# Second block's mixer: decay scores by blocks of eight, the recurrence between the projections, the merge per token tile

## The diff under test

Inside each chunk of 32 tokens the scores are now split in blocks of eight. Only the pairs inside a block are made row by row (8 rows with 1024 to 128 elements a partition, not 32). Pairs of different blocks are made as ordinary products: for i = 1 to 3 the keys of all earlier blocks are scaled by exp(cum at the end of block i-1, minus cum), the queries of block i by exp(cum minus that same value), and a matmul joins them. The GpSimd part is gone; VectorE makes the products with queries and keys itself. Four `dif` buffers go round. The recurrence's chunks f and q are projected first, conv's a and g next; states and outputs stand between projections. ScalarE applies the gates' functions as it evicts and takes over half of several moves. The merge, its transposes and the output projection go by token tile.

TensorE's new order (its helpers hold the matmuls named above; `earlier_blocks` is new):

```diff
+        def earlier_blocks():
+            pe.wait_ge(S("second_scalar"), M2_ACT["kdt"])
+            for h in range(4):
+                for tt in range(TT):
+                    o = h % 2 * T + tt * P
+                    for i in range(3):
+                        t8 = slice(C8 * (i + 1), C8 * (i + 2))
+                        out_ = ps[:, 4 + h // 2, o:o + P].rearrange("p (c t) -> p c t", t=C32)[:, :, t8]
+                        q_ = q_off[:, h, tt * P:(tt + 1) * P].rearrange("p (c t) -> p c t", t=C32)[:, :, t8]
+                        last = pe.matmul(out_, k_off[i][:, h, tt * P:(tt + 1) * P], q_, start=True, stop=True)
...
+        for g in range(4):
+            projection(g)
+        for g in range(4, 8):
+            projection(g)
+            score_row(2 * g - 8)
+            score_row(2 * g - 7)
+        pe.wait_ge(S("second_vector"), M2_DVE["kq"])
+        turn_heads(kd)
+        projection(8)
+        earlier_blocks()
+        projection(9)
+        projection(10)
+        pe.wait_ge(S("in2_ev"), 10)
+        state(0)
+        state(1)
+        projection(11)
+        state(2)
+        state(3)
+        projection(12)
+        state(4)
+        state(5)
+        projection(13)
+        state(6)
+        output(0)
+        projection(14)
+        projection(15)
+        output(1)
+        pe.wait_ge(S("second_vector"), M2_DVE["conv"])
+        turn_heads(cT)
+        projection(16)
+        projection(17)
+        projection(18)
+        pe.wait_ge(S("second_scalar"), M2_ACT["cu_silu"])
+        turn_rows(cu, 4)
+        projection(19)
+        pe.wait_ge(S("second_vector"), M2_DVE["o_n"])
+        turn_rows(o_h, 6)
...
+        branch("co", ucT, 0, 0)
+        pe.wait_ge(S("second_vector"), M2_DVE["oh_ev"])
+        pe.wait_ge(S("second_scalar"), M2_ACT["oh_ev"])
+        branch("ho", ohT, 0, 2).then_inc(st, 1)
+        branch("co", ucT, 1, 4)
+        turn_merged(0)
+        branch("ho", ohT, 1, 6).then_inc(st, 1)
+        for tt in range(TT):
+            pe.wait_ge(S("second_vector"), M2_DVE[f"mt_e{tt}"])
+            pe.wait_ge(S("second_scalar"), M2_ACT[f"mt_e{tt}"])
             for h in range(2):
                 chunk_wait(pe, SEQ[f"mo{h}"])
-                last = pe_tokens(pe, slot(f"mo{h}", 512), 0, 512, mT, tt, 4 + 2 * h + tt)
+                last = pe_tokens(pe, slot(f"mo{h}", 512), 0, 512, mT, tt, 4 * tt + h)
+                if (tt, h) == (0, 0):
+                    turn_merged(1)
```

VectorE's rows and the order of its taps and state steps:

```diff
+        for r in range(C8):
+            d = dif[r % 4][:, :, r:]
+            dve.wait_ge(S("hd_exp"), r + 1)
+            dve.tensor_tensor(d, d, q8[:, :, r:], ALU.mult).then_inc(S("hd_q"), 1)
+            if r + 2 < C8:
+                difference(r + 2)
+            dve.wait_ge(S("hd_q"), r + 1)
+            dve.tensor_tensor(d, d, along(k8[:, :, r], C8 - r), ALU.mult).then_inc(S("hd"), 1)
+            if r == 3:
+                dve.wait_ge(S("second_scalar"), M2_ACT["off_exp"])
...
+        conv_taps(0, 2)
+        dve.wait_ge(S("hd_mm"), C8)
...
+        conv_taps(2, 11)
+        dve.wait_ge(S("second_tensor"), M2_PE["off"])
...
+        conv_taps(11, 18)
+        state_steps(0, 1)
+        conv_taps(18, 22)
+        state_steps(2, 3)
+        conv_taps(22, 26)
+        state_steps(4, 5)
+        conv_taps(26, 30)
+        state_steps(6)
+        conv_taps(30, 31)
```

ScalarE's order up to the last row (`projected(g)` evicts group g, `decay_row(r)` takes Exp of row r):

```diff
+        projected(0)
+        projected(1)
+        act.wait_ge(S("second_vector"), M2_DVE["h_f"])
+        act.activation(lf, f_, ACT.Ln).then_inc(sc, 1)
+        projected(2)
+        act.wait_ge(S("second_vector"), M2_DVE["h_cum"])
+        act.activation(qd, cum, ACT.Exp)
+        act.activation(kd, kd, ACT.Exp)
...
+        projected(3)
+        decay_row(0)
+        decay_row(1)
...
+        decay_row(2)
+        projected(4)
```

More of the change, by code:

```diff
@@ L2164, in mix2_tensor, with turn_heads @@
[L2164 to L2174, removed]
+        def turn_heads(src):
+            for tt in range(TT):
+                for h in range(4):
+                    last = pe.transpose(ps[:, 4 + tt, h * P:(h + 1) * P], src[:, h, tt * P:(tt + 1) * P], ident)
+            last.then_inc(st, 1)
@@ L2189, in mix2_tensor @@
[L2189 to L2204, removed]
+                        q = C32 * (c % 4)
+                        last = pe.matmul(ps[q:q + C32, 6 + tt, h * P:(h + 1) * P], qd[:, h, c * C32:(c + 1) * C32],
+                                         S32[c - 1][:, h, :], start=False, stop=True, skip_group_check=True)
+            last.then_inc(st, 1)
@@ new lines, in branch, with turn_merged @@
+        def branch(name, lhs, tt, b):
+            chunk_wait(pe, SEQ[name])
+            for h in range(2):
+                last = pe_tokens(pe, slot(name, D, 4)[:, :, 512 * h:512 * h + 512], 0, 512, lhs, tt, b + h, 4)
+            return last
+        def turn_merged(tt):
+            pe.wait_ge(S("second_vector"), M2_DVE[f"m{tt}"])
+            for k in range(KD):
+                last = pe.transpose(ps[:, 2 * tt + k // 4, k % 4 * P:(k % 4 + 1) * P], gc[:, tt, k * P:(k + 1) * P], ident)
+            last.then_inc(st, 1)
@@ new lines, in mix2_vector, with conv_taps @@
+        dve.wait_ge(S("in2_ev"), 8)
+        link(dve.tensor_tensor(u_pad[:, :, 30:], aT, sgT, ALU.mult))
+        def conv_taps(first, last_):
+            for tap in range(first, last_):
+                for i in range(4):
+                    w = col("conv_w", 4 * tap + i)
+                    if tap == 0:
+                        last = dve.tensor_scalar(cT[:, i, :], u_pad[:, i, 0:T], w, col("conv_b", i), ALU.mult, ALU.add)
+                    else:
+                        last = dve.scalar_tensor_tensor(cT[:, i, :], u_pad[:, i, tap:tap + T], w, cT[:, i, :],
+                                                        ALU.mult, ALU.add)
+                link(last)
@@ new lines, in mix2_vector, with late @@
+        conv_taps(0, 2)
+        dve.wait_ge(S("hd_mm"), C8)
+        for b in range(2):
+            last = dve.tensor_tensor(ATm[:, 2 * b:2 * b + 2].rearrange("p h a t -> p (h a) t"), bank(6 + b, 4, P),
+                                     over(K("incl8"), 1, 4), ALU.mult)
+        last.then_inc(sv, 1)
+        conv_taps(2, 11)
+        dve.wait_ge(S("second_tensor"), M2_PE["off"])
+        def late(v):
+            return v.rearrange("p x (c t) -> p x c t", t=C32)[:, :, :, C8:]
+        keep = over(K("off32").rearrange("p (c t) -> p c t", t=C32)[:, :, C8:], 1, 4)
@@ new lines, in mix2_vector @@
+        for b in range(2):
+            last = dve.tensor_tensor(late(off_in[:, 4 * b:4 * b + 4, :]), late(bank(4 + b, 4, P)), keep, ALU.mult)
+        link(last)
+        at = late(ATm.rearrange("p h a t -> p (h a) t"))
+        dve.tensor_tensor(at, at, late(off_in), ALU.add).then_inc(sv, 1)
+        conv_taps(11, 18)
[6 more added lines that the diff above has]
+        state_steps(6)
```

401 lines of the change are left out of this document (191 added, 210 removed), and 3 rows, old and new, of tables (FIX, used).

## What the kernel has to compute

```python
h = rms_norm(x, norm_mix_g)
proj = h @ w_in                                   # 10 chunks of 512 columns
c_a, c_g, q_r, f_r, i_r, g_r, gate_c, gate_r = split(proj)
y_conv = silu(layer_norm(causal_depthwise_conv(c_a * sigmoid(c_g), w_dw, b_dw))) @ w_conv   # 31 taps
f = lb + (1 - lb) * sigmoid(f_r);  q = silu(q_r);  k = 1 - f        # 4 heads, 128 channels each
# recurrence per head, chunk by chunk; cum = cumsum(log f) inside a chunk
o_inter = (q * exp(cum)) @ state
scores[t, s] = sum_k q[t,k] * exp(cum[t,k] - cum[s,k]) * k[s,k]      # s <= t, inside the chunk
o = o_inter + scores @ v
state = exp(cum[last]) * state + (k * exp(cum[last] - cum)).T @ v
y_rec = (rms_norm(o) * silu(g_r)) @ w_o
merged = sigmoid(gate_c) * y_conv + sigmoid(gate_r) * y_rec
x = x + merged @ w_mix_out
```

## The kernel as it stood

| | |
|---|---|
| median of 3 runs | 3307.78 us (3307.59 to 3308.46) |
| profiled execution | 3306.46 us, span 3304.7 us |
| TensorE busy | 3060.2 us, 93% of the span |
| VectorE busy | 2224.2 us, 67% |
| ScalarE busy | 1499.0 us, 45% |
| GpSimd busy | 96.2 us, 3% |
| the changed stage | from 2184.3 to about 2518 us of the span |

### One profiled run, no edit

How to read it: one execution, slowest core, us unless ns; L and a number is a source line. 1 busy time by engine, 2 the same in 40 slices (tenths; PEclk the granted TensorE clock), 3 DMA queues, 4 the chain that set the end, 5 groups by cost and what they waited for, 6 DMA issues and landing times.

```text
span 3304.7 us, 41985 instructions
## 1 busy us (share of the span) xinstructions
PE 3060.2 (93%) x17263; PEld 2509.2 (76%) x17263; DVE 2224.2 (67%) x3408; ACT 1499.0 (45%) x1743; POOL 96.2 (3%) x126
## 2 busy tenths in 40 slices
PE   8898998999999998899999999977988689999995
PEld 5785998998888764799999888863345468888884
DVE  1645698776776653498776766657332489999996
ACT  1221344665455411244565444412110178888884
POOL 0000000000000000010000000002200000000000
PEclk9897999999999999899999999989979899999998
DMA  6003365778987532375677988722123169999995
GB/s 240 28 1 120 130 241 191 255 253 321 345 284 285 207 133 105 111 246 204 230 257 273 370 287 296 260 94 98 51 77 146 64 249 404 396 401 397 392 388 203
DMA packets 111838, 746.56 MB, mean 226 GB/s; under 512 B 9200, under 2 KB 42272, under 8 KB 48800
## 3 DMA queue, kind: packets, MB, share of 16 engines
q1 hardware_dynamic: 96064, 640.68, 52.3%
q10 hardware_dynamic: 8256, 73.24, 5.3%
q0 software_dynamic: 7328, 29.97, 2.3%
HBM read 655.25 MB, written 88.60 MB: 225 GB/s over the span
## 4 chain that ended last, share of the span: by engine, by line
PE 84%; DVE 12%; DMA 2%; ACT 2%; issue 1%; ACTq 0%; POOL 0%; SPq 0%; DVEq 0%; POOLq 0%
PE ps L1379 19%; PE ps L1381 18%; PE ps L1380 18%; PE ps L386 8%; PE ps L380 7%; PE ps L1455 2%; PE ps L2116 2%; PE ps L659 1%; PE ps L2136 1%; DVE ring_rounded L1624 1%; DVE rounded L1624 1%; DMA gate_table<-arena 1%; DVE arena L2290 1%; DVE arena L1683 1%; DVE arena L1679 1%
## 5 line engine op out<-in xcount | busy, mean ns | idle before, releaser
L1379 PE MATMUL ps<-rounded 128*128 128x512 f32 (+1 forms) x2048 | 694.1, 339 | 12.3 <-DVE rounded L1624 8.2
L1380 PE MATMUL ps<-rounded 128*128 128x512 f32 (+1 forms) x2048 | 690.9, 337 | 0.0
L1381 PE MATMUL ps<-rounded 128*128 128x512 f32 (+1 forms) x2048 | 690.8, 337 | 0.0
L2751 DVE TENSOR_TENSOR rounded<-ring,rounded 128x1024 fp32r<-128x1024 f32 x420 | 486.5, 1220 | 29.8 <-ACT rounded L2665 27.4
L1379 PEld LDWEIGHTS ps<-rounded 128*128 128x128 f32 x2048 | 391.4, 191 | 53.0 <-issue 10.7
L1380 PEld LDWEIGHTS ps<-rounded 128*128 128x128 f32 x2048 | 391.6, 191 | 40.0
L1381 PEld LDWEIGHTS ps<-rounded 128*128 128x128 f32 x2048 | 391.3, 191 | 40.4
L2665 ACT CAST rounded<-ring 128x1024 fp32r<-128x1024 f32 x420 | 408.6, 1049 | 8.4 <-DMA ring<-in_moe_dram 7.6
L1742 DVE TENSOR_TENSOR rounded<-ring,rounded 128x1024 fp32r<-128x1024 f32 x256 | 313.6, 1225 | 83.1 <-ACT rounded L1563 82.8
L1563 ACT CAST rounded<-ring 128x1024 fp32r<-128x1024 f32 x256 | 267.9, 1047 | 145.6 <-PE ps L1381 129.3
L1379 PE MATMUL ps<-rounded,ring_rounded 128*128 128x256 f32 x1024 | 292.1, 285 | 14.4 <-DVE ring_rounded L1624 14.4
(11 more groups left out here) (565 smaller groups left out, 4529.8 us busy)
## 6 DMA issues: line engine op xcount, KB each, us to landing
ring<-in_peer_dram SPq DMA_DIRECT2D x256, 1024.0 KB, 5.6
ring<-in_moe_dram SPq DMA_DIRECT2D x105, 2048.0 KB, 12.1
ring<-in_wfix_dram SPq DMA_DIRECT2D x39, 2048.0 KB, 7.8
hidden_table<-ring ACTq DMA_DIRECT2D x32, 1024.0 KB, 4.5
gate_table<-arena ACTq DMA_DIRECT2D x16, 2048.0 KB, 11.2
arena<-gate_table SPq DMA_DIRECT2D x32, 1024.0 KB, 8.2
arena<-hidden_table SPq DMA_DIRECT2D x32, 1024.0 KB, 10.4
expert_rows<-lnrow POOLq DMA_DIRECT2D x35, 512.0 KB, 6.9
```

The costliest lines, as they stand in the source:

```text
L1379: pe.matmul(dst, lh, rh, start=start, stop=False, **kw)
L1380: pe.matmul(dst, lh, rl_, start=False, stop=False, **kw)
L1381: return pe.matmul(dst, ll, rh, start=False, stop=stop, **kw)
L2751: dve.tensor_tensor(w_lo[m % NUNIT], unit_raw(m), w_hi[m % NUNIT].bitcast(F32), ALU.subtract)\
```

## Measured

New time over old: 0.9719, so faster.

The changed kernel takes 3215.94 us in the median (3213.32 to 3216.88, 4 runs) beside 3308.12 (3307.59 to 3309.68) for the kernel before: a ratio of 0.9719, 95% interval 0.9702 to 0.9736. The forecast was 3213, the range 3206 to 3233.

What follows compares the result with a forecast made beforehand. TensorE was taken to bound the mixer, with waits at score rows and tail; its terms summed to 232.7 us, 237.8 with allowances against 333.3 before, a gain of 95.5, giving 3213 us; range 3206 to 3233 (8 in 10).

Steps and rivals of the forecast that it cites:

- Projections, 140.5: Second block's mixer, TensorE: 20 projection groups unchanged, first 8 taking 58.01 us, the other 12 82.5; 140.5 us.
- Score rows, 13.8 plus a wait of 0.6: Mixer scores: 8 rows for 32 at 1.72 us each, 13.8 us; TensorE loses 0.6 waiting for an early row.
- Off-block products, 5.4: New products between blocks: 24 fp32 matmuls at 0.22 us from start to start, 5.4 us (4.6 to 7.0).
- allowance of 3 for the clock: Mixer stage: 3 us added to TensorE's sum for stretches in which the clock is down.
- States 6.0, outputs 6.0: Recurrence: 28 state matmuls 6.0 us (4.1 to 8.2); 36 output matmuls between projections 6.0 us (5.3 to 10.5).
- Transposes, 6.0: Mixer: six sets of eight transposes (keys, conv, normed conv, head outputs, merge twice) at 1.0 us each, 6.0 us.
- Branches and output, 55.0: End of the mixer: branches co and ho 13.75 us each, output projection 27.5; 55.0 us.
- Nobody makes TensorE wait: Mixer queues: other engines finish ahead of TensorE apart from 0.6 us at row 1; thinnest slack 2.8 us, merge.
- The clock rival: States, outputs and off-blocks run at half clock and slow the projections behind them: +15 us, 3228; chance 0.11.
- VectorE as the bound: Mixer: short runs or conv taps cost more on VectorE and thin covers go; 5 to 12 us, 3222; chance 0.12.
- the lost gain: Expert stage, downstream, binds on its weights, so the total stays unchanged at 3307; chance 0.025.
- the slow side: Mixer with TensorE at the low clock throughout: 460 us against 333, +127, 3435 in all; chance 0.025.

Runs made afterwards that it cites:

- the late merge: Changed kernel with the per-tile merge undone: both branches of both tiles, then merge transposes, then output projection; 3222.94 us, ratio 0.9736.
- the late recurrence: Changed kernel with state products, state steps and outputs set behind the projections (after group 19) again; 3236.68 us, ratio 0.9779.
- two kernels with more work on VectorE: Changed kernel with 4 or 12 more VectorE products between score mask and third conv tap; 3216.81 us (0.9724) and 3228.68 us (0.9752).
- the one with more on TensorE: Changed kernel with one projection group more (8 matmuls of 512 columns, after group 14); 3222.20 us, ratio 0.9734.
- the old mixer with 8 rows: Kernel before with only the first 8 of its 32 score rows, order, merge and recurrence as before; 3254.22 us, ratio 0.9836.
- the late conv norm: Changed kernel with conv's transposes after group 19 and evictions of groups 16 to 19 before its moves on ScalarE; 3232.57 us, ratio 0.9768.
- the two kernels with spare work: Changed kernel with unused spare matmuls in TensorE's gaps, at three or eight places; 3210.23 us (0.9704) and 3208.12 us (0.9691).
- the second repetition of the changed kernel: Changed kernel again, no edit, on the chip of the kernels with spare matmuls; 3213.68 us, ratio 0.9707.

## Looking back

### Why the prediction was right

The mechanism held, and so did nearly every term. The stage was to take 237.8 us and took 237.4. That it fits to 0.4 is partly luck: the projections and the off-blocks missed by 1 us each, the allowance of 1.5 us for handovers took this up, and the clock that an execution happened to be granted moves the stage by some 3 us (237.4 in three profiles of the changed kernel; the late merge, with 3.2 us from its clock, had 240.6 and not 243.8).

- *Projections, 140.5.* The first five took 37.76, which holds some 3 us of slow start (2.8 forecast); most others took 6.9 each, those between states 7.1. Right to 1 us, but for 2.3 us behind the off-blocks.
- *Score rows, 13.8 plus a wait of 0.6.* 3.60 for two rows with the pipeline's tail, 3.43 from start to start; wait 0.51. Right.
- *Off-block products, 5.4.* 6.45 from start to start in this profile. The pitch was right: 24 matmuls took 5.44 us in the profiles that had a clock of 1.00 there. In this one it was 0.81, and 2.3 us of drag followed. This one place used 3.4 us, a little over the whole allowance of 3 for the clock, for whose size no row had been given.
- *States 6.0, outputs 6.0.* 1.64 a pair and 1.1 for the last: 6.0. Outputs 3.07 and 3.0: 6.1. Right: the first outputs' window has 1.00. I had set a rule against a row here. By the rule of the Trainium skill (TensorE: Matmul & The Clock Gate, "What's actually happening"), that activity releases the throttle, outputs that never idle have the high clock. The trace of this order of work agrees (1.00), though they took 6.1 us and not the 5.3 that I had made of it by halving 10.5; the late recurrence does not agree (busy 9.00 of 9.00 us at 0.50). So being busy did not decide it. Two things differ between the two kernels, and no run separates them: what ran before, wide matmuls (and one state) or seven states of which the later five had lost the clock, and the length of the narrow stretch, 3 to 4 us against some 20.
- *Transposes, 6.0.* 0.87 to 1.05 each from start to start, 5.5 in all. *Branches and output, 55.0.* Right.
- *Nobody makes TensorE wait.* Shifted by the 3.3 us that the stage began later, I had the scores at 2280.3 (measured 2280.7), conv ready at 2322.3 (2322.3), merge slack 2.8 (2.9). The two kernels with more work on VectorE and the one with more on TensorE show the bound by experiment.
- *The clock rival* priced 18.3 us before the allowance (4.5, 2.2, 5 and 6.6), of which 3.4 came true: 1.0 of the 5 at the off-blocks and one of the three drags. At states and outputs nothing did. *VectorE as the bound, the lost gain and the slow side* did not occur: what follows the stage takes 790 us against 787, and the branches and the output projection have 1.00.

The stage gave 95.9 us, the medians of the whole kernel 92.2. The missing 3.7 is in the terms that I had as unchanged. In the first profiles the time before the stage is 3.3 and the time behind it 3.0 us longer than in the one profile of the kernel before; of these 6.3, 1.7 are that the profiled execution of the kernel before lay below its median (I had allowed 1.3) and 0.9 that the changed kernel's lay above. The time before the stage is scatter: it is 2184.1 us in the next profile of the same kernel. The time behind it is longer in every other profile without spare matmuls, 789.9 to 793.6 us against 787.1, but that includes the old mixer with 8 rows (791.8), which speaks against the new mixer as the only cause. By medians on one chip each the change gave 92.2, 92.2 and 95.2 us in three sets. Whether up to 4 us are lost behind the stage or 787.1 was a low value is open: it would take more profiles of the kernel before. Which transfers or clock periods make the scatter, I did not measure.

The weakest estimate came after the prediction: 65 us for the removal of rows alone, measured 57.5. I let the waits shrink with the number of rows, but the four rows with two taps each kept 11.5 us of them. VectorE's timeline of that kernel shows a loop:

```profile
2276.89 1.12 DVE L2320 TENSOR_TENSOR arena<-arena 128x928 f32<-128x928 f32 x1 [2.08 <-PE ps L2116]
2277.94 3.37 DVE L2290 SCALAR_TENSOR_TENSOR arena<-arena,colp 128x256 f32<-128x256 f32 x8
2281.34 1.16 DVE L2332 TENSOR_TENSOR arena<-arena 128x960 f32<-128x960 f32 x1
```

VectorE waits 2.08 us for TensorE's row before it may write the next difference; then it does that, two taps and a product, and TensorE waits 2.27 us for the product (the row of 2282.56 above).

### What to carry to other kernels

When one engine has enough work for a whole stage, write its order first, and give every step of the other engines a cover that is longer than the step: here a slack of 2.9 us at the thinnest place was enough, and nearly half of the gain was idle time, not work. A forecast made by walking the queues with durations from the trace was good to 0.5 us for the stage, part of it by luck; the scatter of the untouched rest was larger than that, so judge such a change by the stage's length in the profile, and take more than one execution of the kernel before as the base. Narrow matmuls were cheaper between wide ones: the same outputs took 6.1 us there and 10.5 behind the states.

### What the runs showed of the hardware

- The same instructions in the same order were granted different clocks in different executions. The off-block stretch took 6.6 us in seven profiles and 5.44 in two others (the late merge and the late conv norm), with the same order of TensorE's instructions ahead of it in all nine. The start of the stage goes with it: in the seven the first five projections took 37.7 to 37.8 us, in the two 36.2 and 36.3 (and 36.2 and 36.5 in the two kernels with spare work, which also had 5.44). What makes an execution one or the other, no run shows. The window of one of the first kind (the second repetition of the changed kernel), then of the second kind (conv norm late):

```profile
2268.80:2275.30 6.50, 6.50 (x50) 6.47 (x48) 6.36 (x16) 0.60 (x1) 0.00 (x0) 0.81 0.00 0
```

```profile
2263.00:2268.40 5.40, 5.40 (x50) 5.36 (x48) 5.29 (x13) 0.60 (x1) 0.00 (x0) 1.00 0.00 0
```

- TensorE was not idle ahead of the first of these windows; it came from 6.84 us of wide matmuls at 1.00. Narrow work alone, without any wait, can be enough for the lower level. Where the off-block products themselves kept 1.00, the clock fell behind them all the same in three of four executions: the pair of wide groups took 15.68 us, and 13.98 in the fourth.
- Narrow matmuls without a pause did not bring the high clock back: busy 9.00 of 9.00 us at 0.50 with the late recurrence, 10.39 of 10.40 in the earlier trace rows.
- Spare matmuls that end at the high clock do not ensure it for the work behind them: behind gaps of 1.0 to 2.7 us the next stretch was granted 0.53, 0.51, 0.69 and 0.50 in four places, and 1.00 in a fifth with the same instructions and gaps as the one of 0.69. Behind gaps of 0.86 us (twice) and 1.12 us it was 1.00.
